# Input projection of a hybrid encoder: pairs of slabs as seven products of halves, with all sums made on chip

## What was changed

Six of the nine slabs are taken in three pairs, and each pair's product is computed from halves of tokens, of the contraction and of columns (one slab is one half) as seven products of eight chunks and three token tiles. Slabs 4, 7 and 8 stay whole, one after each pair. The seven products run in an order in which some go on accumulating in the bank of the one before, so that there are seven evacuations of three tiles for a pair: in the input projection ScalarE copies four of them and VectorE adds three. The output projection uses the same steps for two pairs, all evacuations being adds into x.

Normed tokens are kept unsplit (`a_raw`), with four sums of halves (`s_raw`); each step's token operand is split as it is needed, by ScalarE (high) and VectorE or GpSimd (low), into a ring. The sums of weights are made by GpSimd in the buffers that the weights were loaded into, with one quarter kept in `cache_in` or `cache_out`; `w_sums` in DRAM and the sums on VectorE are gone. For the last lone slab the tokens are split whole, in place. The head norm weights of mixers A and C are applied as a scale per partition when the transposed heads are read from the bank; those of B are multiplied into the rotation's tables by GpSimd. The multiply `gain` is gone, and the rotation keeps four operations on VectorE, with the cosine multiply in place.

```diff
-PRODUCTS = (dict(a=((0, 0),), sign=0, sums=1, b=None, to=(((0, 1), 1), ((1, 1), 1))),
...
+SLAB_PAIRS = ((0, 2), (1, 3), (5, 6))
+LONE = (4, 7, 8)
...
+def product_of(s):
+
+    if s < 2 * KH:
+        return 1 + s // KH, s % KH
+    if s < 6 * KH:
+        n, odd = divmod(s - 2 * KH, 2)
+        return ((7 if odd else 6) if n < KH else (4 if odd else 5)), n % KH
+    return 3, s - 6 * KH
...
+BANK_SET = {1: 0, 6: 0, 5: 0, 3: 0, 2: 1, 7: 1, 4: 1}
+FRESH = (1, 2, 7)
...
+            def pair_step(l, pr, s):
+
+                i = ENTRY_AT["pair", pr, s]
+                c = chunk_of(ENTRIES[i])
+                n = l * CHUNKS + c
+                p, j = product_of(s)
+                pe.wait_ge(w_lo_done, n + 1)
+                a_split(pe, l, i)
+                hi, lo = a_place(l, A_NO[i])
+                for t in range(TH):
+                    pair_bank_free(l, pr, s, t)
+                    out = bank[pair_bank(pr, BANK_SET[p], t)][:]
+                    tokens = slice(t * P, (t + 1) * P)
+                    ends = s in EVAC_AT
+                    pe.matmul(out, hi[:, tokens], w_hi[:, W_AT[n]:W_AT[n] + SLAB], start=j == 0 and p in FRESH, stop=False, skip_group_check=True)
+                    pe.matmul(out, hi[:, tokens], w_lo[:, W_AT[n]:W_AT[n] + SLAB], start=False, stop=False, skip_group_check=True)
+                    last = pe.matmul(out, lo[:, tokens], w_hi[:, W_AT[n]:W_AT[n] + SLAB], start=False, stop=ends, skip_group_check=True)
+                    if ends:
+                        last.then_inc(acc_done, 1)
+                if not ends:
+                    last.then_inc(w_used, 1)
...
+            def a_hi_part(l, i):
+                n = A_NO[i]
+                hi, lo = a_place(l, n)
+                a_here(act, l, i)
+                a_place_free(act, l, n)
+                for cols, src, tiles in a_source(l, i):
+                    ins = nc.scalar.copy(tiled(hi[:, cols], tiles), src)
+                ins.then_inc(a_hi_done, 1)
...
-            def gain(l, s, t):
-                n = HEAD_AT[l, s, t]
-                pool.wait_ge(scaled, n + 1)
-                for kind, mixer, u, m in HEAD_RUNS[s]:
-                    v = y[:, n % Y_SLOTS, u * DH:(u + m) * DH].rearrange("p (h d) -> p h d", d=DH)
-                    g = gains[:, GAIN[kind, mixer], :].unsqueeze(1).broadcast_to([P, m, DH])
-                    ins = nc.gpsimd.tensor_tensor(v, v, g, ALU.mult)
-                ins.then_inc(gained, 1)
+            def weight_sums(l, pr, stage, j):
+
+                n = l * LOADS + LOAD_AT["12 22" if stage == 0 else "21 22", pr, j]
+                left, right = load_place(n)[:, 0, :], load_place(n)[:, 1, :]
+                kept = cache_of(pr)[:, j, :]
+                done = sums_of_weights(l, pr, j)
+                load_here(pool, n)
+                if stage == 0:
+                    cache_here(pool, l, pr, j)
+                    if pr < IN_PAIRS:
+                        pool.wait_ge(w_lo_done, pair_chunk(l, pr, 1, j) + 1)
+                    nc.gpsimd.tensor_tensor(left, right, left, ALU.subtract).then_inc(t3_made, 1)
+                    pool.wait_ge(t3_made, done)
+                    nc.gpsimd.tensor_tensor(kept, left, kept, ALU.add).then_inc(t2_made, 1)
+                else:
+                    pool.wait_ge(t2_made, done)
+                    nc.gpsimd.tensor_tensor(right, right, kept, ALU.subtract).then_inc(t1_made, 1)
+                    nc.gpsimd.tensor_tensor(left, left, kept, ALU.subtract).then_inc(v_made, 1)
...
+            def a_lo_part(l, i):
+                n = A_NO[i]
+                if lo_by_pool(ENTRIES[i]):
+                    return
+                hi, lo = a_place(l, n)
+                dve.wait_ge(a_hi_done, l * A_LAYER + n + 1)
+                for cols, src, tiles in a_source(l, i):
+                    ins = nc.vector.tensor_tensor(tiled(lo[:, cols], tiles), src, tiled(hi[:, cols], tiles).bitcast(F32), ALU.subtract)
+                ins.then_inc(a_lo_dve, 1)
```

More of the change, by code:

```diff
@@ L93 @@
+CHUNKS_OUT = OUT_SLOTS
 CHUNKS = CHUNKS_IN + CHUNKS_GATE + CHUNKS_OUT
 OUT0 = CHUNKS_IN + CHUNKS_GATE
[L95 to L125, removed]
@@ new lines, with pair_bank @@
+N_EVAC = len(EVACS)
+IN_COPIES = [e for e, x in enumerate(EVACS) if not x[4]]
+IN_ADDS = [e for e, x in enumerate(EVACS) if x[4]]
+EVAC_SLOTS = ((12, 13, 14), (16, 16, 16), (31, 31, 31), (32, 32, 32), (47, 47, 47), (48, 49, 50), (56, 56, 56))
+BANKS_BEFORE = {STEP_OF[6, 0]: 0, STEP_OF[7, 0]: 1, STEP_OF[5, 0]: 2, STEP_OF[4, 0]: 3, STEP_OF[3, 0]: 4}
+LAST_EVAC = {(0, 0): 1, (0, 1): 5, (1, 1): 4, (1, 0): 6}
+PARITY = (0, 1, 0, 0, 1)
+def pair_bank(pr, which, t):
+    return TH * (PARITY[pr] ^ which) + t
@@ new lines, in lone_order @@
+def lone_order(u):
+    first = 1 - PARITY[u]
+    order = [(k, x) for k in range(KC - 2) for x in (first, 1 - first)]
+    return order + [(k, x) for x in (first, 1 - first) for k in (KC - 2, KC - 1)]
+ENTRIES = []
+for _u in range(IN_PAIRS):
+    ENTRIES += [("pair", _u, s) for s in range(PAIR_STEPS)] + [("lone", _u, k, x) for k, x in lone_order(_u)]
+assert len(ENTRIES) == IN_SLOTS
+ENTRIES += [("pair", IN_PAIRS + p, s) for p in range(OUT_PAIRS) for s in range(PAIR_STEPS)]
+ENTRY_AT = {x: i for i, x in enumerate(ENTRIES)}
@@ new lines, in entry_counts @@
+def entry_counts():
+    done, acc, used = [], 0, 0
+    for x in ENTRIES:
+        if x[0] == "pair" and x[2] in EVAC_AT or x[0] == "lone" and x[2] == KC - 1:
+            acc += TH
+            done.append((True, acc))
+        else:
+            used += 1
+            done.append((False, used))
+    return done, acc, used
+ENTRY_DONE, ACC_LAYER, USED_LAYER = entry_counts()
+COPIED_LAYER = IN_PAIRS * TH * (len(IN_COPIES) + 2)
+ADDED_LAYER = IN_PAIRS * TH * len(IN_ADDS)
+OUT_LAYER = OUT_PAIRS * TH * N_EVAC
@@ new lines, with lo_by_pool, a_ring_places @@
+A_LAYER = len(A_ENTRIES)
+A_FIRST_OUT = A_NO[IN_SLOTS]
+A_RING = 4
+A_EARLY = 2
+A_LEAD = 3
+W_LEAD = 4
+def lo_by_pool(entry):
+    if entry[0] == "lone":
+        return entry[3] == 1
+    _, pr, s = entry
+    if s % 2 or 2 * KH <= s < 6 * KH:
+        return False
+    return not (pr == IN_PAIRS and s < 4)
+A_LO_POOL = np.cumsum([lo_by_pool(ENTRIES[i]) for i in A_ENTRIES]).tolist()
+A_LO_DVE = [n + 1 - x for n, x in enumerate(A_LO_POOL)]
+def a_ring_places():
+    at, now = [], 0
+    for _ in range(DEPTH):
+        for n in range(A_LAYER):
+            q = n - A_FIRST_OUT
+            at.append((2, 3, 0, 2, 3, 0, 1)[q] if 0 <= q < 7 else now)
+            now = 2 if q == 6 else (at[-1] + 1) % A_RING
+    old = [max((m for m in range(max(0, n - 8), n) if at[m] == at[n]), default=None) for n in range(len(at))]
+    return at, old
@@ L462, in post_schedule @@
+HEAD_SLOT = head_slots()
+IN_HEADS = sorted(HEAD_SLOT, key=HEAD_SLOT.get)
+assert len(set(HEAD_SLOT.values())) == len(HEAD_SLOT) == TT * sum(1 for s in range(NS_IN) if HEAD_RUNS[s])
 def post_schedule():
     work = {}
[L465 to L475, removed]
+    for s, t in IN_HEADS:
+        for step, lag in (("sums", 0), ("scale", 2), ("rope", 4), ("turn", 7), ("store", 9)):
+            work.setdefault(HEAD_SLOT[s, t] + lag, []).append((step, s, t))
@@ L487, with norm_slots @@
+RAW_PLACE = {x: (place, n) for place, order in PLACE_ORDER.items() for n, x in enumerate(order)}
 NORM_TILES = TT // 2
 NORM_GROUPS = 2
+def norm_slots():
+    first = {(k, 0): k - 4 for k in range(KC)}
+    for j in range(KH):
+        first[j, 1], first[KH + j, 1] = 8 + 2 * j, 9 + 2 * j
+    later = {}
+    for j in range(4):
+        for g in range(2):
+            later[j, g] = 55 + j - OUT_SLOTS
+            later[4 + j, g] = 59 + j - OUT_SLOTS
+        later[8 + j, 0] = 80 + j - OUT_SLOTS
+        later[8 + j, 1] = 107 + j - OUT_SLOTS
+        later[12 + j, 1] = 108 + j - OUT_SLOTS
+        later[12 + j, 0] = 3 + j
+    return [first] + [later] * (DEPTH - 1)
@@ new lines @@
+SQUARES_IN = [{} for _ in range(DEPTH)]
+SQUARE_NO = {}
+for _l in range(DEPTH):
+    for _n, (_slot, _s, _t) in enumerate(SQUARE_SLOTS[_l]):
+        SQUARES_IN[_l].setdefault(_slot, []).append((_s, _t))
+        SQUARE_NO[_l, _s, _t] = _l * NS_OUT * TT + _n
+assert all(x == sorted(x, key=lambda y: y[0]) for x in SQUARE_SLOTS)
+HALF_SQUARED = {(l, g): max(SQUARE_NO[l, s, t] for s in range(NS_OUT) for t in range(g * TH, (g + 1) * TH)) + 1
+                for l in range(DEPTH) for g in range(2)}
@@ new lines, with load_places @@
+LOADS_OUT_AT = {}
+for _n in range(LOADS_OUT + W_RAW, LOADS):
+    LOADS_OUT_AT.setdefault(max(0, RAW_LOADS[_n][0]), []).append(_n)
+def load_places():
+    at, old, ends = [], [], [(-100, None)] * (W_RAW + 1)
+    for l in range(DEPTH):
+        for n, (_, kind, pr, _, _) in enumerate(RAW_LOADS):
+            narrow = kind == "gate" or (kind, pr) == ("lone", IN_PAIRS - 1) or LOADS_OUT <= n < LOADS_OUT + W_RAW
+            place = min(range(W_RAW if narrow else W_RAW + 1), key=lambda x: ends[x][0])
+            at.append(place)
```

(149 more changed lines are left out.)

1471 lines of the change are left out of this document (920 added, 551 removed).

## What the kernel has to compute

```python
for l in range(DEPTH):                       # DEPTH = 2
    h = rms_norm(x, ln_g[l]).astype(x.dtype)
    proj = jnp.einsum('bsd,de->bse', h, w_in[l])
    qa, ka, va, ga, qb, kb, vb, gb, qc, kc, vc, gc = jnp.split(proj, points, axis=-1)
    ya = window_sink_attention(rms_norm(heads(qa), q_norm_a[l]), rms_norm(heads(ka), k_norm_a[l]),
                               heads(va), sink_a[l], rel_bias)
    yb = global_axial_attention(axial_rope(rms_norm(heads(qb), q_norm_b[l]), ang_row, ang_col),
                                axial_rope(rms_norm(heads(kb), k_norm_b[l]), ang_row, ang_col), heads(vb))
    yc = dilated_mixture_attention(rms_norm(heads(qc), q_norm_c[l]), rms_norm(heads(kc), k_norm_c[l]),
                                   heads(vc), rel_bias)
    mix = jnp.concatenate([ya * silu(ga), yb * silu(gb), yc * silu(gc)], axis=-1)
    x = x + jnp.einsum('bse,ed->bsd', mix, w_out[l])
```

## Baseline

| | |
|---|---|
| median of 3 runs | 2769.73 us (2763.45 to 2770.7) |
| span of the profiled execution | 2769.8 us |
| PE busy | 2732.1 us (99%) |
| DVE busy | 1609.7 us (58%) |
| ACT busy | 1184.4 us (43%) |
| POOL busy | 763.8 us (28%) |
| mean DMA rate | 160 GB/s |

### Its profile

The page is one execution under the profiler, slowest core; times in us unless marked ns, Lnnn a source line. Parts: engine busy times, 40 slices in busy tenths (PEclk is TensorE's granted clock), DMA queues, the critical chain, the costliest instruction groups (busy, mean ns, idle before and its releaser), DMA issues. The chain is left out here.

```text
span 2769.8 us, 43315 instructions
## 1 busy us (share of the span) xinstructions
PE 2732.1 (99%) x14505; PEld 2447.6 (88%) x14505; DVE 1609.7 (58%) x3865; ACT 1184.4 (43%) x2813; POOL 763.8 (28%) x882
## 2 busy tenths in 40 slices
PE   8999999999999999999999999999999999999999
PEld 7888899988999999988888888999889999999887
DVE  3345644434676677677743465444346767776776
ACT  4322222224565566544542222222246655665443
POOL 0333333320343344300003334333203433443000
PEclk9999999999999999999999999999999999999999
DMA  5356566668544542464524565656774445325535
GB/s 175 106 183 200 180 185 188 181 179 233 142 132 123 128 112 82 177 219 130 197 85 142 176 195 173 200 170 188 191 218 134 117 118 149 101 69 217 192 122 182
DMA packets 436214, 442.52 MB, mean 160 GB/s; under 512 B 97591, under 2 KB 327127, under 8 KB 435996
## 3 DMA queue, kind: packets, MB, share of 16 engines
q1 hardware_dynamic: 435996, 439.77, 53.3%
HBM read 313.91 MB, written 125.75 MB: 159 GB/s over the span
## 5 line engine op out<-in xcount | busy, mean ns | idle before, releaser
L1834 ACT CAST w_hi<-w_raw 128x512 fp32r<-128x512 f32 x640 | 397.0, 622 | 697.8 <-PE bank L1605 430.6
L1603 PE MATMUL bank<-w_hi,act_hi 128*128 128x512 f32 x1728 | 689.2, 399 | 0.0
L2120 DVE TENSOR_TENSOR w_lo<-w_raw,w_hi 128x512 fp32r<-128x512 f32 x640 | 460.1, 722 | 384.9 <-ACT w_hi L1834 383.3
L1605 PE MATMUL bank<-w_hi,act_lo 128*128 128x512 f32 x1728 | 679.0, 393 | 0.0
L1604 PE MATMUL bank<-w_lo,act_hi 128*128 128x512 f32 x1728 | 677.6, 392 | 0.0
L1605 PEld LDWEIGHTS bank<-w_hi,act_lo 128*128 128x128 f32 x1728 | 372.6, 216 | 54.1
L1603 PEld LDWEIGHTS bank<-w_hi,act_hi 128*128 128x128 f32 x1728 | 373.3, 216 | 50.1
L1604 PEld LDWEIGHTS bank<-w_lo,act_hi 128*128 128x128 f32 x1728 | 373.3, 216 | 48.7
L1659 PE MATMUL bank<-act_hi,w_hi 128*128 128x384 f32 x1024 | 349.2, 341 | 0.0
L1661 PE MATMUL bank<-act_hi,w_lo 128*128 128x384 f32 x1024 | 346.3, 338 | 0.0
L1660 PE MATMUL bank<-act_lo,w_hi 128*128 128x384 f32 x1024 | 345.7, 338 | 0.0
(11 more groups left out here) (136 smaller groups left out, 4406.5 us busy)
## 6 DMA issues: line engine op xcount, KB each, us to landing
w_raw<-w_in SPq DMA_DIRECT2D x144, 512.0 KB, 4.8
w_sums<-sum_out SPq DMA_DIRECT2D x32, 1280.0 KB, 6.7
w_raw<-w_sums SPq DMA_DIRECT2D x80, 512.0 KB, 4.0
sum_in<-w_out SPq DMA_DIRECT2D x64, 512.0 KB, 5.6
heads_t<-turned SPq DMA_DIRECT2D x240, 128.0 KB, 2.4
q_t<-heads_t SPq DMA_DIRECT2D x192, 128.0 KB, 2.1
k_t<-keys_t SPq DMA_DIRECT2D x48, 384.0 KB, 5.8
w_raw<-w_out SPq DMA_DIRECT2D x32, 512.0 KB, 3.7
```

The lines of the kernel that those rows point to most:

```text
L1603: pe.matmul(acc[t][:], hi, w_hi[:, W_AT[n]:W_AT[n] + SLAB], start=(k == 0), stop=False)
L1605: last = pe.matmul(acc[t][:], lo, w_hi[:, W_AT[n]:W_AT[n] + SLAB], start=False, stop=(k == KC - 1))
L1834: nc.scalar.copy(w_hi[:, W_AT[n]:W_AT[n] + SLAB], w_raw[:, load % W_RAW, j, :]).then_inc(w_hi_done, 1)
L2120: nc.vector.tensor_tensor(w_lo[:, W_AT[n]:W_AT[n] + SLAB], w_raw[:, load % W_RAW, j, :], w_hi[:, W_AT[n]:W_AT[n] + SLAB].bitcast(F32), ALU ...
```

## Expected

TensorE was taken to bound the kernel: 2769.8 us less 97 us of matmuls gives an ideal of about 2673 us, and 30 us of waits bring it to 2702 us, 8 in 10 between 2670 and 2750.

## Timing with the edit

Slower: a run takes 2.7% more time than it did.

The changed kernel took 2840.91 us in the median (2836.65 to 2848.47, four runs), against 2769.94 us for the kernel before in the same runs: 1.0269 times as long, 95% interval 1.0249 to 1.029. It is 71 us slower where 68 us faster had been forecast.

What follows compares the result with a forecast made beforehand.

Steps and rivals of the forecast that it cites:

- TensorE bounds the kernel: Whole kernel: TensorE busy 2732 of 2769.8 us; 432 fewer input-projection matmuls at 0.224 us save 97 us, all on the path.
- The waits cost 30 us: Over both layers, mostly the input stages: TensorE's waits for other engines were put at 30 us.
- the ideal 2673 us: Whole kernel: the time of about 2673 us if all 97 us of saved matmuls came off the end.
- VectorE's load: Input stage, per layer: VectorE's operations sum to 430 us of about 535 us, 80%, against 43% in the stretch before.
- The waits lie mostly in the input stages: The 30 us of waits fall mostly in the input stages; output projection's TensorE time stays, start and tail about alike.
- The way to the other side: Head stretches and rotations: VectorE's queue falls behind, 0.25 us in each of 528 input steps, 132 us, about 2805; slower 0.08.
- The granted clock: Input projection, stretch 400 to 460 us: read as 1.00, with no loss from a lower clock in the forecast.

Runs made afterwards that it cites:

- the run with the least contention: Changed kernel with 2-column weight sums, powers over 6 elements added, GpSimd's token low parts replaced by zero writes: 2718.83 us, 0.9832 of the kernel before.

## Review

### Why the prediction was wrong

**Main cause.** The change moved the weight sums onto GpSimd: 320 two-input operations over 128x512, most of them 1.3 to 1.8 us long. A VectorE operation with both inputs in SBUF that begins while one of them runs does not get on until it ends: the low part of a chunk of weights took 0.68 us when no GpSimd operation was under way and 1.33 us in the mean when a large two-input one was. VectorE makes the low parts of all weights and of most tokens from two such inputs, and the change had given it about 250 us of new work (1860 us busy in the run with the least contention, against 1610 before); the contention took it to 2219 us busy. It falls behind in its program's order, the low parts and the adds that empty the banks come late, and TensorE stands still, up to 5.2 us at a time. With GpSimd given about the same time in operations over 6 elements per partition, and the sums cut to 2 columns, the kernel took 2725 us instead of 2841: 116 us are the contention. With the same sums cut to 2 columns and no time put in their place it took 2698 us: another 26 us are GpSimd's own lateness.

- *TensorE bounds the kernel, and 432 fewer matmuls at 0.224 us give 97 us, all on the path.* Right. The count fell by exactly 432, and with the sums cut to 2 columns the kernel was 67 us faster than before, the rest of the 97 us being waits that remained.
- *The waits cost 30 us.* This is the step that failed: its term for the waits was priced from a VectorE that GpSimd leaves alone. The time beyond the ideal 2673 us was 168 us. With the large sums replaced by as much GpSimd time over few elements it was 52 us, and with short sums and nothing in their place 25 us. So without the contention the term was still some 20 us short, but the time would have lain in the range forecast.
- *VectorE's load, 0.70 us for the low part of a chunk, 0.54 for a token half, 0.69 for the scaling, 80% of the stage.* The prices were those of an undisturbed VectorE. In the changed kernel the means, disturbed or not, were 0.89 (699 us in 784 operations), 0.80 (441 us in 552) and 1.03. VectorE was busy 84% of the input stage of layer 0, and 75% with the same GpSimd time over few elements: the sum of the work was about right, and its price under GpSimd's sums was missing. The trace before had the warning: there too VectorE made weight sums while GpSimd multiplied gains over whole chunks. The line of the kernel before, 60 to 520 us:

```profile
L2388 DVE TENSOR_TENSOR sum_out<-sum_in 128x512 f32<-128x512 f32 x66 | 55.8, 877 | 0.0
```

  Same shape, same engine as the low part of weights at 0.70 us in the same stretch. The mean hides two prices: over the whole kernel before, 36 of the 160 such sums began under a large two-input operation of GpSimd and took 1.51 us, and the other 124 took 0.68. I read GpSimd's new sums as work on an idle engine.
- *The waits lie mostly in the input stages.* Only just: little was left for the output projection. The input projection ended level (1250 us before, 1249 after, both layers), so it lost its 97 us to waits; the output projection, with no matmul saved, took 74 us longer. Its weight sums, once made during the input stage at leisure, now run on GpSimd beside it. With sums cut to 2 columns it took 245 and 235 us in the two layers, against 274 and 265 in the changed kernel and 234 and 231 before, so 59 of the 74 us hang on the sums.
- *The way to the other side: VectorE's queue falls behind in the head stretches and TensorE waits, about 2805 us.* VectorE's queue did fall behind, but elsewhere and for another reason, and the cost was higher. A pair is 56 steps of nine matmuls, and eight steps take 16.3 us when nothing waits. In nine of the ten pairs steps 16 to 23, beside which GpSimd makes sums, took 23 to 26 us; in the first pair of layer 1 they took 18.4, and its worst were the eight before, 23.5. In the first output pair of each layer steps 24 to 31 took 27 us. With the sums cut short, steps 16 to 23 took 16.3 to 20.8 us. The lone slabs, which hold most of the head work, took 70 to 76 us in the changed kernel and with short sums alike.
- *The granted clock.* I had counted none. After TensorE had waited for about 4 us, from 272 to 276 us of the changed kernel, it was 0.50 (1.2 GHz) for some 6 us, and in the whole kernel about 120 matmuls at 0.43 us cost 24 us, of which 17 are gone with short sums (about 35 matmuls). This adds to the loss and does not start it.
- *Contention needs a full VectorE to cost time.* This I expected of the kernel before with 505 us of two-input operations over 168 columns added on GpSimd. It became only 16 us slower, VectorE rising from 1610 to 1699 us, and TensorE's waits for VectorE did not grow. That load was in shorter pieces and spread wider, so how much of the difference is VectorE's slack and how much the milder load is open.

Not tried: the same sums on VectorE, or on GpSimd in shorter pieces.

### What to carry to other kernels

Large two-input work given to GpSimd is not free for VectorE. Before it is moved, count VectorE's operations with two SBUF inputs that will run beside it, and price those that begin under a GpSimd operation as waiting for its end. GpSimd can be held up too, for as long as VectorE has such operations back to back. In the profile, compare operations of one shape on VectorE between moments where GpSimd is idle and where it runs large two-input operations; operations with an input in a bank, or with one input, serve as the control. A group's mean hides the two prices. The longest waits in this kernel, up to 5.2 us, came at the step where a bank is reused one step after its product ends, behind an engine whose queue was late.

### What the runs showed of the hardware

- VectorE's subtract of two SBUF tensors, 128x384: 0.55 us beside a GpSimd operation on 8 elements per partition, 1.62 us beside a GpSimd sum of 128x512 that had begun 0.4 us earlier.
- A GpSimd operation over few elements does not hold VectorE up, though it is as long: with 320 powers over 6 elements per partition of 1.53 us each in the kernel, the 288 low parts of 128x512 that began under a GpSimd operation over few elements took 0.69 us, as with none under way.
- GpSimd is held too. A sum of 128x512 took 1.29 us when it began with no such VectorE operation running and 1.71 us in the mean otherwise. One lasted 10.7 us, while VectorE ran 21 operations on SBUF tensors without a pause.
- GpSimd's one-input multiplies of 128x256 to 128x512 (L3253) also held VectorE's low parts up: those of weights that began under one took 0.81 us in the mean (59 of them), against 0.68.
- VectorE's operations with one input in a bank (0.68 us) and its reduction (0.64 us) kept their time throughout.
- A GpSimd write without a read (128x384, 0.42 us) left VectorE's two-input operations at 0.66 us.
- After TensorE had stood still for about 4 us (272 to 276 us of the changed kernel), the granted clock was 0.50 for the next 6 us, matmuls of 512 columns following each other at 0.43 us.
